# Mixture-of-experts stage of a two-layer decoder: experts taken in order of token count, with two slot sizes and a longer weight ring

**Profiler page.** One profiled execution on the slowest core, in us unless ns is written; L12 is line 12 of the kernel. 1 busy time (PEld: TensorE's weight loads), 2 busy tenths in 40 slices (PEclk: granted clock), 3 DMA queues, 4 the chain that ended last, 5 costly groups with the idle time before them and its releaser, 6 DMA issues. The chain is left out here.

```text
span 1613.3 us, 21748 instructions
## 1 busy us (share of the span) xinstructions
PE 1490.2 (92%) x8798; PEld 812.9 (50%) x8798; DVE 411.8 (26%) x1017; ACT 292.8 (18%) x528; POOL 10.0 (1%) x12
## 2 busy tenths in 40 slices
PE   6999997699999999999689999968999999999994
PEld 3878874344344444444288877434444444443441
DVE  0158742211111111111136635131111111111111
ACT  2233322111011010111123554021101011110111
POOL 0000000000000000000000100000000000000000
PEclk9999978799999999999889998978999999999997
DMA  9311014899999999999053340258999999999981
GB/s 292 109 53 54 3 54 165 330 415 403 412 411 401 412 411 405 407 411 413 32 210 135 127 157 1 104 226 354 407 412 412 400 412 411 411 401 410 412 343 40
DMA packets 85544, 458.90 MB, mean 284 GB/s; under 512 B 10960, under 2 KB 16208, under 8 KB 36208
## 3 DMA queue, kind: packets, MB, share of 16 engines
q1 hardware_dynamic: 85488, 458.10, 71.2%
HBM read 457.03 MB, written 1.05 MB: 284 GB/s over the span
## 5 line engine op out<-in xcount | busy, mean ns | idle before, releaser
L1635 PE MATMUL bank<-rawffn,xgffn 128*64 128x512 f32 x2048 | 451.9, 594 | 0.0
L1635 PEld LDWEIGHTS bank<-rawffn,xgffn 128*64 128x64 f32 x2048 | 144.3, 137 | 277.9 <-issue 274.1
L1675 PE MATMUL bank<-rawffn,aTffn 128*64 128x512 f32 x1024 | 233.8, 598 | 18.9 <-DVE aTffn L1583 18.9
L1583 DVE TENSOR_TENSOR aTffn<-bank,sgffn 128x256 f32<-128x256 f32 x64 | 27.2, 424 | 659.2 <-ACT sgffn L1555 659.2
L2143 PE MATMUL bank<-uT,wr 128*128 128x256 f32 x640 | 145.0, 386 | 0.0
L1605 PE MATMUL bank<-selffn,uxffn 128*128 128x128 f32 x1024 | 131.7, 283 | 10.4 <-DVE selwffn L1575 9.1
L1605 PEld LDWEIGHTS bank<-selffn,uxffn 128*128 128x128 f32 x1024 | 122.5, 196 | 35.6 <-issue 24.3
L1553 ACT COPY gusffn<-bank 128x512 f32<-128x512 f32 x64 | 37.5, 586 | 560.7 <-PE bank L1635 560.7
L1675 PEld LDWEIGHTS bank<-rawffn,aTffn 128*64 128x64 f32 x1024 | 67.8, 136 | 140.2 <-issue 109.6
L2143 PEld LDWEIGHTS bank<-uT,wr 128*128 128x128 f32 x640 | 122.7, 194 | 18.5 <-issue 1.9
L1644 PE MATMUL bank<-ysffn,selTffn 64*128 64x512 f32 x512 | 127.2, 615 | 1.6 <-DVE ysffn L1593 1.6
(11 more groups left out here) (354 smaller groups left out, 1094.5 us busy)
## 6 DMA issues: line engine op xcount, KB each, us to landing
rawffn<-in_moe_w_gate SPq DMA_DIRECT2D x128, 1024.0 KB, 6.7
rawffn<-in_moe_w_up SPq DMA_DIRECT2D x128, 1024.0 KB, 8.8
rawffn<-in_moe_w_down SPq DMA_DIRECT2D x128, 1024.0 KB, 7.4
wr<-in_ssm_w_in SPq DMA_DIRECT2D x10, 2048.0 KB, 8.5
wr<-in_hyb_w_in SPq DMA_DIRECT2D x5, 2048.0 KB, 8.3
wo<-in_ssm_w_out SPq DMA_DIRECT2D x4, 2048.0 KB, 10.7
wr<-in_hyb_w_in SPq DMA_DIRECT2D x1, 1760.0 KB, 11.2
zz<-in_hyb_w_out SPq DMA_DIRECT2D x1, 1536.0 KB, 6.4
```

The lines of the kernel that those rows point to most:

```text
L1635: i = T.matmul(bank[GU_BANK][CAP * m:CAP * m + CAP, :], xg[:, odd, k, :], raw[:, slot, (k % 4) * FH:(k % 4 + 1) * FH], start=(k == 0), sto ...
L1675: i = T.matmul(bank[Y_BANK][CAP * n:CAP * n + CAP, :], aT[:, j, :], raw[:, slot, jj * D + n * BANK:jj * D + (n + 1) * BANK], start=(j == 0 ...
```

**Starting point.**

| what | value |
|---|---|
| median of 3 executions | 1619.54 us |
| lowest, highest | 1615.23, 1619.87 us |
| span of the profiled execution, first to last instruction | 1613.3 us |
| TensorE busy | 1490.2 us, 92% of the span |
| VectorE, ScalarE busy | 411.8 us (26%), 292.8 us (18%) |
| moved by the DMA engines | 458.90 MB, mean 284 GB/s |
| mean granted TensorE clock | 0.956 of full speed |

**Task.**

```python
def hier_moe(u, wg, bg, we, be, w_gate, w_up, w_down):
    t = u.reshape(-1, d_)                                   # 256 tokens x 1024
    pg = jax.nn.softmax((t @ wg + bg).astype(f32), -1)      # 4 groups
    g_val, g_idx = lax.top_k(pg, 1)                         # one group for each token
    le = (t @ we + be).astype(f32).reshape(-1, MOE_GROUPS, MOE_EPG)
    le_sel = jnp.take_along_axis(le, g_idx[:, :, None], 1)[:, 0]
    e_val, e_idx = lax.top_k(jax.nn.softmax(le_sel, -1), MOE_TOPK)   # two of its 8 experts
    e_w = e_val / jnp.sum(e_val, -1, keepdims=True) * g_val
    ...
    for grp in range(MOE_GROUPS):
        act = silu(einsum('td,edf->tef', t, w_gate[sl])) * einsum('td,edf->tef', t, w_up[sl])
        out = out + jnp.einsum('tef,efd->td', act * comb[:, grp, :, None], w_down[sl])
```

**Change tried.** The router also forms a key for each expert, from its token count (with large constants that put experts 0, 1 and 2 first), and VectorE sorts the 32 keys after the first pair's selection. The expert stage follows that order: nine pairs with 64 slots, then seven pairs with 32 slots. A pair of 32 slots uses four column quarters of TensorE: gate and up, each for the two halves of the contraction, and the turning matmul adds the halves. SyncE and VectorE read the expert's number from the sorted table. The ring holds 18 chunk slots, three experts, and the router block requests three experts. The loops are mostly unrolled: three pair bodies are looped twice, the other ten pairs are written out.

```diff
+CAP, CAP_S = 64, 32
+RING = 3
+FIXED = RING
+BIG = 18
+OVER = 12
...
-    NSLOT = 2 * CHUNKS
+    NSLOT = RING * CHUNKS
...
+    MAIN_PLAN = "L" * (BIG // 2) + "S" * ((EXPERTS - BIG) // 2)
+    LOOPED = range(1, 4)
+    ROUNDS = 2
...
-                for e in range(2):
+                for e in range(FIXED):
                     for c in range(CHUNKS):
                         load_chunk(sp, main_pass, e, e, c)
...
+                did(V.scalar_tensor_tensor(out=key[:, 0, :], in0=rb[:, 2 * EXPERTS:3 * EXPERTS], scalar=float(EXPERTS),
+                                           in1=C("key"), op0=ALU.mult, op1=ALU.add))
...
+        def ordered_expert(eng, table, s):
+
+            return eng.value_load(table[0:1, bass.ds(s, 1)], min_val=0, max_val=EXPERTS - 1)
+
+        FREED = (1, 1, 2, 2, 3, 4)
+
+        def load_expert(sp, ps, b0, e, s, ph, waits):
+
+            for c in range(CHUNKS):
+                if waits:
+                    sp.wait_ge(ps.s["used"], USES * (b0 + s - RING) + FREED[c])
+                load_chunk(sp, ps, e, ph, c)
+
+        def main_sync(sp, ps, b0):
+
+            sp.wait_ge(ps.s["order"], layer + 1)
+            with sp.Fori(1, EXPERTS // RING) as i:
+                for ph in range(RING):
+                    load_expert(sp, ps, b0, ordered_expert(sp, seq, i * RING + ph), i * RING + ph, ph, True)
+            for s in range(EXPERTS // RING * RING, EXPERTS):
+                load_expert(sp, ps, b0, ordered_expert(sp, seq, s), s, s % RING, True)
...
+            def sort():
+
+                for r in range(EXPERTS // 8):
+                    now, then = key[:, r % 2, :], key[:, (r + 1) % 2, :]
+                    did(V.max(out=high[:, :], in_=now))
+                    did(V.max_index(out=ranked[:, 8 * r:8 * r + 8], in_max=high[:, :], in_values=now))
+                    if r < EXPERTS // 8 - 1:
+                        did(V.match_replace(out=then, in_to_replace=high[:, :], in_values=now, imm_value=-FIRST_KEY))
+                V.tensor_copy(seq[:, :], ranked[:, :]).then_inc(S["order"], 1)
...
+            def project_s(odd, t, ph, landed):
+
                 if not odd:
...
+                    pe.wait_ge(S["xb"], p0 + t + 1)
+                for k in range(4):
+                    for half in range(2):
+                        for m in range(2):
+                            c = 2 * half + m
+                            if k == 0:
+                                pe.wait_ge(ps.raw[CHUNKS * ph + c], landed)
+                            i = T.matmul(bank[GU_BANK][CAP_S * c:CAP_S * c + CAP_S, :], xg_s[:, odd, 4 * half + k, :],
+                                         raw[:, CHUNKS * ph + c, k * FH:(k + 1) * FH], start=(k == 0), stop=(k == 3))
+                        if k == 3:
+                            i.then_inc(S["used"], 1)
...
+                    if small:
+                        i = T.matmul(bank[TURN_BANK][:, j * CAP:(j + 1) * CAP], gus[:, j, :], C("ident64"), start=True,
+                                     stop=True)
...
+            def down_s(ph, landed):
+
+                for jj in range(2):
+                    for half in range(2):
+                        slot = CHUNKS * ph + 4 + half
+                        if jj == 0:
+                            pe.wait_ge(ps.raw[slot], landed)
+                        for n in range(2):
+                            c = 2 * n + half
+                            i = T.matmul(bank[Y_BANK][CAP_S * c:CAP_S * c + CAP_S, :], aT_s[:, 2 * half + jj, :],
+                                         raw[:, slot, jj * D + n * BANK:jj * D + (n + 1) * BANK],
+                                         start=(jj == 0), stop=(jj == 1))
+                        if jj == 1:
+                            i.then_inc(S["used"], 1)
```

More of the change, by code:

```diff
@@ L47 @@
 EXPERTS, EG, EPG, FH = 32, 4, 8, 512
-CAP = 64
+CAP, CAP_S = 64, 32
 DC = 2048
 CHUNKS = 6
+RING = 3
+FIXED = RING
+BIG = 18
+OVER = 12
+FIRST_KEY = 16384.0
 def columns(spec):
@@ L67 @@
                          ("headones", 2), ("headsum", 32), ("headspread", 512), ("ident64", CHK), ("slots", 128),
+                         ("slots_s", 128), ("key", 32),
                          ("scankeep", 256), ("strict_upto", 2 * CHK),
@@ L102, in shape_tables @@
     put("slots", np.tile(np.arange(P) % CAP, (P, 1)))
+    put("slots_s", np.tile(np.arange(P) % CAP_S, (P, 1)))
+    e = np.arange(EXPERTS)
+    put("key", np.tile(np.maximum(FIXED - e, 0) * FIRST_KEY - e, (P, 1)))
     put("scankeep", np.tile((np.arange(SEQ) % CHK != 0), (P, 1)))
@@ L1331, in build @@
     ACC = (4, 5, 6, 7)
-    EVENTS = ("used", "sel", "ga", "gb", "misc", "xa", "xb", "pt", "gus", "turned", "silu", "act", "y", "sc", "shift")
+    EVENTS = ("used", "sel", "ga", "gb", "misc", "xa", "xb", "pt", "gus", "turned", "silu", "act", "y", "sc", "shift",
+              "order")
+    MAIN_PLAN = "L" * (BIG // 2) + "S" * ((EXPERTS - BIG) // 2)
+    OVER_PLAN = "L" * (OVER // 2)
+    LOOPED = range(1, 4)
+    ROUNDS = 2
+    main_turns = [len(range(ph, EXPERTS, RING)) for ph in range(RING)]
     class Pass:
@@ L1353, in experts @@
         tiles_i = sb(moe, "ti" + tag, [P, 1], I32)
+        key = sb(moe, "key" + tag, [P, 2, EXPERTS])
+        high = sb(moe, "high" + tag, [P, 8])
+        ranked = sb(moe, "ranked" + tag, [P, EXPERTS], U32)
+        seq = sb(moe, "seq" + tag, [P, EXPERTS], I32)
         raw = sb(moe, "raw" + tag, [P, NSLOT, DC])
@@ L1358, in experts, with load_chunk @@
                 a["moe_w_down"][layer].rearrange("e (p k) f -> e p (k f)", p=P)]
-        def load_chunk(sp, ps, e, odd, c):
+        def load_chunk(sp, ps, e, ph, c):
             src, half = (srcs[c % 2], c // 2) if c < 4 else (srcs[2], c - 4)
-            slot = CHUNKS * odd + c
+            slot = CHUNKS * ph + c
             sp.dma_start(raw[:, slot, :], src[bass.ds(e, 1), :, half * DC:(half + 1) * DC].rearrange(
@@ L1513, in experts @@
         ys = sb(moe, "ys" + tag, [P, BANK])
[L1515 to L1525, removed]
-            S = ps.s
[L1528 to L1561, removed]
@@ L1563, in dve_pass, with every_pair @@
-        def dve_pass(dve, ps, b0, p0):
+        xg_s = flat(xg[:, :, :, :], "x", "k", "s")[:, 0:2 * KD * CAP_S].rearrange("p (x k s) -> p x k s", x=2, k=KD)
+        sel_s = flat(sel[:, :, :, :], "t", "x", "s")[:, 0:HALVES * 2 * CAP_S].rearrange(
+            "p (t x s) -> p t x s", t=HALVES, x=2)
+        sg_s, aT_s = (flat(x[:, :, :], "j", "s")[:, 0:4 * CAP_S].rearrange("p (j s) -> p j s", j=4) for x in (sg, aT))
+        def every_pair(eng, plan, looped, run):
+            for t0 in range(len(plan)):
+                if not looped or t0 < LOOPED[0] or t0 >= LOOPED[0] + ROUNDS * len(LOOPED):
+                    run(t0, 0)
+                elif t0 == LOOPED[0]:
+                    with eng.Fori(0, ROUNDS) as i:
+                        for t1 in LOOPED:
+                            run(t1, i)
@@ new lines, in pair_of @@
+        def pair_of(plan, t0):
+            return plan[t0] == "S", plan[t0 + 1:t0 + 2] == "S", t0 == 0, t0 == len(plan) - 1
+        def ordered_expert(eng, table, s):
[6 more added lines that the diff above has]
+                load_chunk(sp, ps, e, ph, c)
@@ new lines, in main_sync, with over_sync @@
+        def main_sync(sp, ps, b0):
[5 more added lines that the diff above has]
+                load_expert(sp, ps, b0, ordered_expert(sp, seq, s), s, s % RING, True)
+        def over_sync(sp, ps, b0, tau):
+            e = ordered_expert(sp, ranked, 0)
+            sp.wait_ge(ps.s["shift"], tau)
+            load_expert(sp, ps, b0, e, 0, 0, False)
+            for s in range(1, OVER):
+                load_expert(sp, ps, b0, ordered_expert(sp, ranked, s), s, s % RING, s >= RING)
@@ new lines, in act_pass, with evict_x, run @@
+        def act_pass(act, ps, b0, p0, plan, looped):
+            S = ps.s
+            def evict_x(half, gathered, taken, t, small):
+                act.wait_ge(S[gathered], p0 + t + 1)
+                dst, n = (xg_s, CAP_S) if small else (xg, CAP)
+                nc.scalar.copy(dst[:, :, 4 * half:4 * half + 4, :].rearrange("p x k s -> p k x s"),
+                               bank[SIDE_BANK][:, 0:8 * n].rearrange("p (k x s) -> p k x s", k=4, x=2)).then_inc(
+                    S[taken], 1)
+            evict_x(0, "ga", "xa", 0, False)
+            evict_x(1, "gb", "xb", 0, False)
+            def run(t0, i):
+                small, next_small, first, last = pair_of(plan, t0)
+                t = i * len(LOOPED) + t0
+                n, to = (CAP_S, sg_s) if small else (CAP, sg[:, :, :])
+                for odd in range(2):
+                    e = t * 2 + odd
+                    act.wait_ge(S["used"], USES * (b0 + e) + 2)
+                    nc.scalar.copy(gus[:, :, :], bank[GU_BANK][:, :].rearrange("p (q j) -> p j q", j=4)).then_inc(
+                        S["gus"], 1)
+                    act.wait_ge(S["turned"], b0 + e + 1)
```

(161 more changed lines are left out.)

**Estimate beforehand.** TensorE was taken to bound the expert stage by little, then the loads; layer 1's stage ending near 1551 instead of 1592.7 us saves 41 us, both layers 83, giving 1537 us, range 1518 to 1575.

**Outcome.** Faster: a run takes 4.3% less time than it did.

The changed kernel takes 1547.02 us (median of 4, 1545.25 to 1556.48) where the kernel before took 1618.14 us beside it (1615.23 to 1619.87): a ratio of 0.9567, with a 95% interval of 0.9537 to 0.9598. That is 71 us less. The profiled executions' spans are 1543.4 us after, from an execution of 1545.25 us, and 1613.3 us before; the difference of 69.9 us is what the traces have to account for.

What follows compares the result with a forecast made beforehand.

Steps and rivals of the forecast that it cites:

- TensorE was the bound before: Expert stage before the change: TensorE sets the pace by little, 15.4 us for each of 32 experts, its projection never awaiting weights.
- Four column quarters halve projection and down: Small experts on TensorE: four quarters should halve a projection's 7.06 us and a down's 3.65 us, saving about 75 us a layer.
- estimate of 10 us for a small expert: Expert stage, small pairs: a small expert was to cost TensorE about 10 us.
- Then the loads bound the stage at about 422 GB/s: Expert stage after the change: weight loads at 422 GB/s take 14.9 us an expert, 477 us for 32.
- The ring's third expert keeps the loads going through the router: Router before the expert stage: the third expert of the ring keeps loads going; no separate size given.
- The large experts use up the lead, at 2 to 5 us: Expert stage, 18 large experts at 15.4 us: they use up the loads' lead, which may cost 2 to 5 us.
- About 5 us follow the last chunk: End of the expert stage: after the last chunk, down, eviction and scatter take about 5 us.
- the 83 us predicted: Both expert stages: 41 us saved in layer 1 and as much in layer 0, 83 us together.
- the prediction's sum: Layer 1 loads: 477 us from the first request at 1066.19 us, plus 2 to 5 us for the lead used up.
- Rival, half clock in the small pairs: Small pairs: TensorE awaiting chunks drops to half clock, 20 us an expert, total about 1675 us; slower by over 0.3% given 0.05.

**Why the prediction was right, and where a term was off.**

The main cause, in short: before the change TensorE bound the expert stage at 15.4 us for an expert, with the DMA engines only some 3% below their best rate. Narrower column tiles for 14 of 32 experts cut TensorE's work there to 10.8 us, and the stage then ran into the next limit, the time to bring in 201 MB of weights for each layer. Measured from the first weight request to the last scatter, it fell from 529 and 527 us (layers 0 and 1) to 494 and 491 us, and the kernel from 1618.14 to 1547.02 us (1537 predicted, within the range of 1518 to 1575). The steps of the prediction, one by one:

- **TensorE was the bound before.** Right. With three experts of ring and every expert in 64 slots, the loads ran at 420 GB/s, ended 40 us ahead of TensorE, and the kernel took 1619.18 us, ratio 1.0 to before. The row that had said so was the projection's idle time of 0.0 beside a DMA share that also read 1.00: the busy share did not tell which of the two was waiting for the other, and the idle time did.
- **Four column quarters halve projection and down.** Right: 7.06 us became 3.62 us, and 3.65 became 1.92 us. The Trainium skill, TensorEngine Tiling (Array Packing), Overview, Theoretical Speedup, gives up to 2x where the small dimension is at most 64 and up to 4x where it is at most 32; by that rule the step from 64 slots to 32 is worth up to 2, and the trace has 7.06 / 3.62 = 1.95. The prediction's estimate of 10 us for a small expert came to 10.8 us: turning the result takes 8 records (1.10 us) where a large expert has 4 (0.66 us), and TensorE stands for 0.51 us before the first projection of each small pair. As the loads then bound the stage, this cost nothing.
- **Then the loads bound the stage at about 422 GB/s.** Right. The windows of the small pairs read 421 GB/s, so 32 experts take 478 us (477 predicted). The cause was shown from both sides: 32 slots for nearly all experts took away more of TensorE's work and left the kernel at 1550.21 us, while half the bytes for the small experts brought it to 1493.53 us (one execution), the pace of TensorE. The Trainium skill, DMA: Bandwidth & Descriptors, Bandwidth, Where 436 GB/s comes from, puts the ceiling of a core's 16 ports at 435 GB/s; 421 is 97% of it, so requests alone have little more to give here.
- **The ring's third expert keeps the loads going through the router.** Right: with two experts the ring was full before TensorE began, and the loads of layer 0 fell to 339 and 126 GB/s in the windows from 290 and 300 us; with three they ran on at 419. It is worth something only with small pairs behind it. With a ring of two and the small pairs kept, the kernel took 1581.84 us, 35 us more than with three. The ring alone gained 0, the small pairs alone 38, together 71 us: the lead that the ring builds up while TensorE is slow is used when TensorE becomes fast.
- **The large experts use up the lead, at 2 to 5 us.** They did hold the loads, for about 2 us in layer 0: the windows from 520 to 590 us read 409, 406 and 413 GB/s in three of them and 378 in the last, against 421, which adds up to 1.9 us. In layer 1 one window read 404, which is 0.4 us. But the stage's end did not show it: with 32 slots for all but the first pair, where almost no large expert could hold them, the loads of layer 0 ended 1.8 us earlier (from 322 GB/s against 395 in the window from 740 us), yet the last projection was released at 746.60 us against 746.50, and the stage was no shorter (494.4 against 494.1 us).
- **About 5 us follow the last chunk.** This is the term that was mis-sized. It counted a down projection, an eviction and a scatter. From the windows the loads end near 749.4 us in layer 0 and 1514.3 us in layer 1, and the last scatters end at 759.94 and 1523.49: 10.5 and 9.2 us. When the last gate or up chunk lands, most of the last expert's projection is still to do, because a small expert's projection has the contraction index as its outer loop and needs all four chunks in each step. Then come the scatter of the expert before, the turning, down and scatter: 12.0 us from 1511.48, and the last two chunks arrive meanwhile. The two layers' tails make 10 us of the 13 between the 83 us predicted and the 70 of the traces. The other 3 to 4 us lie before the loads' end. It came 482.2 us after the first request in layer 1, where the prediction's sum gives about 480, its 2 us for the large experts included, and 483.6 us in layer 0, for which it made no sum of its own. Part of this is the start: in layer 0 the window up to 270 us has 127 GB/s, 1.3 MB, where 421 GB/s from the first request at 265.83 would have brought 1.8 MB, and the router's own loads are among them. The cause of the rest stays open.
- **Rival, half clock in the small pairs.** A time of 1675 us did not come, but there was some of this: the mean granted clock was 0.95 from 640 to 750 us of layer 0, where TensorE was busy 94.0 of 110 us, and 0.83 in the last 10 of them, where it was busy 7.12 us; so most of the stretch ran at the full 2.4 GHz and a part at 1.2. As the loads bound that stretch, a slower TensorE cost nothing until the tail: the last 26 records of the projection took 5.04 us in layer 0 against 3.62 us in layer 1, 1.4 us.

**What to carry to other kernels.**

Where two limits lie close together (here 15.4 us of TensorE against 14.9 us of loads for an expert), price a change by the next limit and not by the work that it removes: 4.6 us less for each of 28 experts, 129 us, came to 70. A deeper ring is worth nothing by itself behind a steady slow consumer; it becomes worth about its depth, here one expert's load of 14.9 us (16.8 and 14.0 us measured for the two stages), when the consumer turns faster later on. At the end of a stage that is bound by loads, count the work that still waits for the last chunks along the program's order, and not only the step that reads the very last one.

**What the runs showed of the hardware that was not expected.**

- With the longer ring alone, every expert in 64 slots, the median time from issue to landing rose from 7.5 to 10.2 us for a chunk, while the rate over the large pairs of layer 0 rose from 405 to 420 GB/s. A longer landing time was the sign of a fuller queue, not of a slower one. (In the changed kernel, whose small pairs wait for the loads, it was 14.7 us.)
- Column tiles paid in full only where their operands were all there: a projection in four quarters took 3.62 us with all chunks present, and 5.5 us of busy time on average (beside its waits) with 32 slots for all but the first pair, where chunks came one by one.
- Sorting 32 keys on VectorE, four rounds of maximum, index and replacement, took 3.1 us, from 1059.69 to 1062.83 us in layer 1, well before the first slot of the ring came free at 1070.09 us.
